# Moving sixteen modulation rows three chunks later in a chunked RWKV-7 scan

### Which function is being tuned?

```python
def ada_params(c, w, b):
    m = jax.nn.silu(c) @ w + b          # w: (1024, 6 * 1024), c: 1 prompt row and 8 sample rows
    m = m.reshape(c.shape[0], N_ADA, 1, D_MODEL)
    return [m[:, i] for i in range(N_ADA)]

def wkv7_step(state, inp):
    r_t, w_t, k_t, v_t, a_t, b_t = inp
    sa = jnp.einsum('bhij,bhj->bhi', state, a_t)
    state = (state * w_t[:, :, None, :] + sa[..., None] * b_t[:, :, None, :]
             + v_t[..., None] * k_t[:, :, None, :])
    y = jnp.einsum('bhij,bhj->bhi', state, r_t)
    return state, y
...
    state, y = lax.scan(wkv7_step, wkv_prev.astype(f32), xs)   # 1024 prompt tokens, 16 heads of 64
...
        xp = xp + mp[2] * op
        hp = pre_norm(xp, norm2_g[i], mp[3], mp[4])
        xp = xp + mp[5] * sq_relu_mlp(hp, mlp_up[i], mlp_down[i])
```

### What does the change do?

The rows are multiplied in chunks 4 to 10 where it was 1 to 7, in the same numbers per chunk; the two turns go from chunks 5 and 8 to 8 and 11. The first four loads go out in chunks 3 and 4 where it was 0 and 1; every later load follows the row whose slot it takes, as before.

```diff
-        ADA_ROWS = {1: 2, 2: 2, 3: 2, 4: 2, 5: 3, 6: 3, 7: 2}
-        ADA_TURN = {5: 0, 8: 1}
+        ADA_ROWS = {4: 2, 5: 2, 6: 2, 7: 2, 8: 3, 9: 3, 10: 2}
+        ADA_TURN = {8: 0, 11: 1}
+        FIRST_LOADS = 3
...
-                if c < 2:
-                    for r in range(2 * c, 2 * c + 2):
+                if FIRST_LOADS <= c < FIRST_LOADS + 2:
+                    for r in range(2 * (c - FIRST_LOADS), 2 * (c - FIRST_LOADS) + 2):
                         load_ada(r)
```

### Where does the old version spend its time?

The page is one execution under the profiler, slowest core; times in us unless marked ns, Lnnn a source line. Parts: engine busy times, 40 slices in busy tenths (PEclk is TensorE's granted clock), DMA queues, the critical chain, the costliest instruction groups (busy, mean ns, idle before and its releaser), DMA issues.

```text
span 1145.0 us, 24096 instructions; the slowest of 8 cores (1133.2 to 1145.0 us)
## 1 busy us (share of the span) xinstructions
PE 994.9 (87%) x10166; PEld 897.1 (78%) x10166; DVE 627.5 (55%) x1113; ACT 471.5 (41%) x825; POOL 116.6 (10%) x110
## 2 busy tenths in 40 slices
PE   4678999989999788857678878999999999899996
PEld 3277689988999687735467767998989898699996
DVE  2655848779379944253334787655545554332223
ACT  5247957667332433323232345544444442520001
POOL 0351212111212110000001320000000000000000
PEclk9689899999999887988888988999999999899998
DMA  9962788998775984698947377786868434068883
GB/s 289 259 185 79 244 248 230 256 254 209 194 234 172 258 243 121 180 311 234 297 105 190 134 240 248 254 290 224 291 241 311 148 111 148 26 229 271 287 292 112
DMA packets 180312, 247.54 MB, mean 216 GB/s; under 512 B 76752, under 2 KB 142980, under 8 KB 173422
## 3 DMA queue, kind: packets, MB, share of 16 engines
q1 hardware_dynamic: 165948, 197.13, 56.7%
q10 hardware_dynamic: 10146, 27.84, 7.9%
q0 software_dynamic: 4112, 21.04, 5.5%
HBM read 199.80 MB, written 46.43 MB: 215 GB/s over the span
## 4 chain that ended last, share of the span: by engine, by line
PE 44%; DVE 6%; DMA 4%; ACT 2%; issue 2%; SPq 1%; POOL 0%; DVEq 0%; ACTq 0%
PE t_acc L2626 13%; PE t_acc L2608 7%; PE t_acc L2610 6%; PE t_acc L2609 6%; PE c_pU L2040 2%; DMA c_AG<-scr_At 2%; DMA c_panels<-in_ada_w 2%; PE c_pG L2040 2%; PE t_aux L334 1%; PE c_pD L2040 1%; PE c_pA L2040 1%; SPq L1971 1%; DVE t_wL L2493 1%; PE c_pY L334 1%; PE c_pK L2068 1%
## 5 line engine op out<-in xcount | busy, mean ns | idle before, releaser
L1431 PE MATMUL kvr_acc<-hxH,kvr_wH 128*128 128x344 f32 x312 | 104.2, 334 | 5.6 <-ACT kvr_work L1482 3.5
L2486 ACT ACTIVATE t_wH<-c_panels 128x1024 fp32r<-128x1024 f32 x76 | 79.8, 1050 | 52.9 <-PE t_acc L2610 52.9
L1433 PE MATMUL kvr_acc<-hxH,kvr_wL 128*128 128x344 f32 x312 | 101.1, 324 | 0.0
L1432 PE MATMUL kvr_acc<-hxL,kvr_wH 128*128 128x344 f32 x312 | 101.1, 324 | 0.0
L2608 PE MATMUL t_acc<-t_AL,t_wH 128*128 128x258 f32 x320 | 93.1, 291 | 4.3 <-DVE t_AL L2900 3.2
L2493 DVE TENSOR_TENSOR t_wL<-c_panels,t_wH 128x1024 fp32r<-128x1024 f32 x76 | 93.3, 1229 | 0.9 <-ACT t_wH L2486 0.9
L2610 PE MATMUL t_acc<-t_AH,t_wL 128*128 128x258 f32 x320 | 91.5, 286 | 0.0
L2609 PE MATMUL t_acc<-t_AH,t_wH 128*128 128x258 f32 x320 | 91.3, 285 | 0.0
L2608 PE MATMUL t_acc<-t_HL,t_wH 128*128 128x258 f32 x288 | 84.9, 295 | 4.0 <-DVE t_HL L2984 4.0
L2609 PE MATMUL t_acc<-t_HH,t_wH 128*128 128x258 f32 x288 | 84.6, 294 | 0.0
L2610 PE MATMUL t_acc<-t_HH,t_wL 128*128 128x258 f32 x288 | 84.6, 294 | 0.0
(11 more groups left out here) (456 smaller groups left out, 2325.7 us busy)
## 6 DMA issues: line engine op xcount, KB each, us to landing
c_panels<-in_tail_panels SPq DMA_DIRECT2D x78, 1024.0 KB, 5.9
t_ada_ring<-in_ada_w SPq DMA_DIRECT2D x24, 1024.0 KB, 9.0
c_panels<-in_ada_w ACTq DMA_DIRECT2D x16, 1024.0 KB, 10.6
ada_ring<-in_ada_w SPq DMA_DIRECT2D x8, 1024.0 KB, 15.1
scr_BK<-kvr_work SPq DMA_DIRECT2D x32, 256.0 KB, 5.8
hx_saved<-hx SPq DMA_DIRECT2D x8, 516.5 KB, 3.9
kvrb_hx<-hx_saved ACTq DMA_DIRECT2D x8, 516.5 KB, 6.1
scr_A<-lora_oa POOLq DMA_DIRECT2D x8, 516.0 KB, 4.2
```

The source lines that it names most:

```text
L1431: pe.matmul(out, wH[:, s, b, :], net.HH[:, b, t], start=(b == 0), stop=False)
L1432: pe.matmul(out, wH[:, s, b, :], net.HL[:, b, t], start=False, stop=False)
L1433: ins = pe.matmul(out, wL[:, s, b, :], net.HH[:, b, t], start=False, stop=(b == DB - 1))
L2486: act.activation(wH[:, t], ring[:, r, u % 2], ACT.Copy).then_inc(s_whi, 1)
```

### What were the times without the change?

| what | before |
|---|---|
| median of 3 runs | 1142.75 us (1141.47 to 1149.89) |
| profiled execution | 1146.82 us |
| its span, slowest core (6) | 1145.0 us; the cores from 1133.2 |
| granted TensorE clock, core 6 | 0.919 |
| TensorE busy | 994.9 us, 87% |
| VectorE busy | 627.5 us, 55% |
| ScalarE busy | 471.5 us, 41% |
| HBM traffic | 215 GB/s over the span |

### What was expected?

The prediction took TensorE in the scan to be bound by transfers: 14 us gained from earlier stops, less 5 us of new waits, net 9 us, giving 1134 us with a range of 1123 to 1144.

### What happened to the run time?

The edit saved 1.1% of the run time.

The changed kernel takes 1138.43 us (median of 4, 1126.98 to 1144.66) against 1143.26 us for the one before; the ratio is 0.9886, with a 95% interval of 0.9836 to 0.9935. Timed again on another chip it took 1133.88 against 1137.59 us, a ratio of 0.9958 (0.9929 to 0.9987). It is faster, by half a per cent to a little over one. The medians count every execution; the ratios leave the disturbed ones out, without which the changed kernel's median on the second chip is 1131.83 us.

A forecast was written before the change was run, and what follows sets the result against it.

The forecast's parts named there:

- What bounded the scan: From the scan's start at about 478 us, TensorE is bound by transfers, standing still 13.5 us before chunk 4's key products.
- The early stop, 14 us: Before chunk 4's key products: 13.5 us and chunk 2's 2.5 us removed, less about 2 us for VectorE, 14 us gained.
- The 2.5 us for the values of chunk 2: TensorE's 2.5 us wait for the values of chunk 2, taken as removed by the change.
- The one-token step on VectorE: In the scan, this step comes closer to the path and takes back about 2 us, an estimate.
- The row waits stay: Last rows still load in the chunk that multiplies them; their waits, up to 10.5 us, stay, now in chunks 9 and 10.
- Five us of new waits: Chunks 3 to 10 must fit 49 us of rows and the scan's own loads; an estimated 5 us is paid back.
- the free time of the DMA engines before chunk 11: 13 us of free transfer time in 577 to 602 us, expected to take part of the rows and scan loads.
- the way to a slower kernel: Chunk 12 and 13 loads meet last rows, row waits double by 10.5 us, early stop shifts later: about 1151 us; slower 0.06.
- A gain of 9 us: Net over the kernel: 14 us gained in the scan, less 5 us of new waits.
- The tail moves with the scan: The tail starts after the scan and moves with it, so the net 9 us stays.

### Why was the prediction right in its sum, and where its terms were off?

**What bounded the scan: right.** The prediction said that TensorE is bound by transfers there. With a quarter of the bytes of the rows (the sixteen 1 MB weight loads that the change moves), and the same products in the same chunks, the kernel before ran in 1105.5 us where it took 1137.6, and the changed kernel in 1107.4 where it took 1133.9. That is the main cause of the outcome: moving the rows changes only what their 17 MB collide with. In the mean of the cores, three quarters of their bytes cost the scan 33 us where they were early (185.2 or 186.6 against 152.7 us) and 23 us where they are late (177.0 against 154.2); the change saves the 8 to 10 us between. In the kernel before, the stop for the columns of chunk 4 (15.6 us in the mean) and the waits for the rows themselves (12.9 us) make up 28.5 of the 33 us; where the rest lies is not shown.

**The early stop, 14 us: right in cause, 2.5 us too small.** TensorE stood before the key products of chunk 4, whose columns (`c_AG`) SyncE loads. Without the early row loads these landed in time, on every core of two profiles. Part of the lateness lay in the issuing: SyncE took 6.1 to 19.0 us, by core, to issue the two loads beside the rows, and 1.3 to 2.0 us after the change (the slowest core before, then after; start us, us, line, transfer):

```profile
486.96 19.01 SPq L1971 DMA_DIRECT2D c_AG<-scr_At  x2
```

```profile
490.46 1.74 SPq L1972 DMA_DIRECT2D c_AG<-scr_At  x2
```

Chunks 0 to 3 fell from 51.7 to 35.2 us, 16.5 us. The prediction read 13.5 us from the slowest core, which had the shortest such stop of the eight; the others had 14.4 to 19.7. The 2.5 us for the values of chunk 2 stood on that core alone; after the change four cores of the second chip wait 1.1 to 2.6 us for the values of chunk 8. The one-token step on VectorE did come closer to the path, as was estimated at 2 us: TensorE's wait for VectorE ahead of chunk 4 grew from its usual 2.22 to 3.57 us, 1.4 us more. The trace of the changed kernel (start us, us, operation, wait before it; VectorE's last piece of the step, what stood behind it, and the two waits):

```profile
511.24 0.69 DVE L1819 TENSOR_TENSOR step_S<-step_S,step_vec 128x512 f32<-128x512 f32 x1
511.96 1.41 DVE L2266 TENSOR_TENSOR c_AG<-c_pG,const 64x512 f32<-64x512 f32 x2
```

```profile
504.85 1.37 PE L2041 MATMUL c_pU<-c_W,c_AG 128*64 128x64 f32 x32 [2.22 <-DVE c_W L2303]
...
515.45 1.67 PE L2041 MATMUL c_pU<-first_W,c_AG 128*64 128x64 f32 x32 [3.57 <-DVE first_W L2303]
```

**The row waits stay: right.** They were 10.5 us before and 12.5 after on the slowest core, 12.9 and 12.2 in the mean of the eight, now in chunks 8 to 10 where the prediction said 9 and 10. Those chunks took 37.3 us instead of 25.9, and with two rows in every chunk from 3 to 10, each loaded one chunk ahead, 25.9 again, with six rows in them where the change puts eight. With a quarter of the bytes they took 25.6 us with all eight: the price was the late loads, not the products.

**Five us of new waits: the term that was mis-sized.** The prediction expected the transfers between chunks 3 and 10 to fit, with the free time of the DMA engines before chunk 11 taking part of them, and put 5 us down for what did not, without a row behind that size. The free time was used (the DMA share there went from 0.47 to 0.94), but a second stop for columns appeared before chunk 8's key products, 8.9 us long in the mean of the cores and up to 13.8. That the early stop would shift to a later chunk had been named only as the way to a slower kernel. It did shift, at about half its length, so the kernel still gained. The other half of that way, row waits that double, did not come. (Its figure of 1151 us is 2 us less than 1142.75 and the 10.5 us named for it.) About 5 of the 7.4 us that the new stop took on the second chip come from SyncE's order: it waits for a 4 KB store of the sample step ahead of those loads, and with that store put behind them the stop was 2.6 us and the scan took 173.4 us instead of 177.0. What makes the store and the columns slow is the rows: with a quarter of their bytes the columns landed in at most 8.8 us instead of 22.9, and the stop was gone with the store left where it is.

**The sum: near, in part by luck.** A gain of 9 us was forecast, 14 less 5. In the mean of the cores chunks 0 to 3 gave 16.5 us where 14 were forecast, and the second stop took 8.9 where 5 were: two misses that partly cancel. The scan gained 7.7 us (185.2 to 177.5): 18.5 by chunk 7, of which 11.4 are given back in chunks 8 to 10, where the row waits now stand, and the rest behind them. In time it was 1.1% on the first chip, about 13 us and so more than the scan gained, and 0.4% on the second, 5 us. The second stop's length differs between the cores of one execution (2.0 to 13.6 us), and the time is that of the slowest.

**The tail moves with the scan: right.** After the scan the kernels took 465 to 466 us each, the kernel before among them, at a granted clock of 0.98 or 0.99 on the slowest core from 660 to 860 us; the 475.8 and 470.3 us of the first two profiles go with a lower clock in those two executions (0.93 and 0.95 in the same stretch). Those 5.5 us between them are not the change's.

How the two queues share the engines can be read from the DMA view of the new stop, 525 to 554 us (queue, kind: packets, MB, share of 16 engines; q10 is ScalarE's, the rows; q1 is SyncE's):

```profile
q10 hardware_dynamic: 882, 6.43, 66.6%
q1 hardware_dynamic: 3531, 2.11, 31.1%
```

The packets of ScalarE's queue hold 7.3 KB in the mean (6.43 MB over 882), those of the scan's own loads 0.6 KB (2.11 MB over 3531), and the rows take two thirds of the engines. The Trainium skill, DMA: Bandwidth & Descriptors, section "Queues, rings and completion order", states that each DMA engine takes turns between its queues by the packet. The trace agrees in so far as the queue of small packets fell behind beside the rows and not beside a quarter of them, but the packets that it counts do not alternate one for one: SyncE's queue moved four for each of ScalarE's. A quarter of the bytes was also a quarter of the packet's size, as ScalarE's queue moved 4594 packets around the scan either way, 17.73 MB in the changed kernel (440 to 680 us) and 5.15 MB with a quarter of the rows' bytes (478 to 640 us):

```profile
q10 hardware_dynamic: 4594, 5.15, 12.3%
```

So the runs do not part the size of the packets from the number of bytes.

### What carries over to other kernels?

Before a load is moved out of a full stretch, its whole price is worth measuring by running with a fraction of its bytes: here three quarters of the rows' bytes cost the kernel before 33 us in the mean of the cores, of which the waits under the load's own name showed 13. Where the bytes stay, a stop that is moved can return where the issuing queue next has its loads late, as it did here before chunk 8; so the queue that issues the dependent loads should be read along with the transfers, small stores with a wait behind them above all. The rows that were loaded in the chunk that uses them put their landing on the path (8.1, 11.6 and 8.9 us on the slowest core); with one chunk of lead the chunks concerned took 11.3 us less, and more than half of it went to other stops.

### What did the runs show of the hardware that was not expected?

The rows' products cost the scan nothing. With a quarter of the rows' bytes, chunks 8 to 10 took 25.6 us with eight rows in them and 25.6 without any, and chunks 0 to 3 took 34.1 us with six rows and 35.1 without. TensorE waits there for VectorE anyway: with the rows late and a quarter of their bytes 2.22 us in a chunk without rows and 0.37 us in one with two, at the same line:

```profile
507.50 1.15 PE L2042 MATMUL c_pU<-c_W,c_AG 128*64 128x64 f32 x32 [2.22 <-DVE c_W L2304]
...
527.34 1.15 PE L2042 MATMUL c_pU<-c_W,c_AG 128*64 128x64 f32 x32 [0.37 <-DVE c_W L2304]
```

Issuing was slow where the transfers were. SyncE took 9.84 us to issue the two 128 KB loads of one chunk's values in the changed kernel, and 2.12 us with a quarter of the rows' bytes:

```profile
534.49 9.84 SPq L1965 DMA_DIRECT2D first_W<-scr_V  x2
```

```profile
532.92 2.12 SPq L1966 DMA_DIRECT2D first_W<-scr_V  x2
```
